# GpSimd's subtraction for the low part of a frame unit's weights as four instructions of 128x256

**Profiler page.** How to read it: one execution, slowest core, us unless ns; L and a number is a source line. 1 busy time by engine, 2 the same in 40 slices (tenths; PEclk the granted TensorE clock), 3 DMA queues, 4 the chain that set the end, 5 groups by cost and what they waited for, 6 DMA issues and landing times. The chain is left out here.

```text
span 918.4 us, 15619 instructions; the slowest of 8 cores (915.4 to 918.4 us)
## 1 busy us (share of the span) xinstructions
PE 883.2 (96%) x6160; PEld 741.2 (81%) x6160; DVE 518.4 (56%) x1070; ACT 396.7 (43%) x935; POOL 310.2 (34%) x250
## 2 busy tenths in 40 slices
PE   5899999999999999999999999999999999999997
PEld 3567878887888788788878887887878889999996
DVE  5373576358446725763583467258533422398886
ACT  6236442735274354527442743554273411233323
POOL 3743433145143314331450433143303000055553
PEclk9999999999999999999999999999998999999999
DMA  8303002000211200020002102000204828789993
GB/s 248 124 23 116 24 24 92 24 24 24 92 34 37 89 27 25 24 92 24 25 24 92 46 25 92 24 24 1 70 1 144 273 92 278 272 278 325 317 323 111
DMA packets 21848, 91.91 MB, mean 100 GB/s; under 512 B 3088, under 2 KB 4368, under 8 KB 16016
## 3 DMA queue, kind: packets, MB, share of 16 engines
q1 hardware_dynamic: 21776, 90.92, 29.8%
HBM read 90.38 MB, written 0.52 MB: 99 GB/s over the span
## 5 line engine op out<-in xcount | busy, mean ns | idle before, releaser
L305 PE MATMUL psum<-n_hi,w_hi 128*128 128x512 f32 x512 | 232.1, 453 | 14.4 <-DVE n_lo L1171 10.2
L305 PE MATMUL psum<-n_hi,w_lo 128*128 128x512 f32 x512 | 203.5, 397 | 0.0
L305 PE MATMUL psum<-n_lo,w_hi 128*128 128x512 f32 x512 | 203.4, 397 | 0.0
L305 PEld LDWEIGHTS psum<-n_hi,w_hi 128*128 128x128 f32 x512 | 97.9, 191 | 29.7 <-issue 15.4
L305 PEld LDWEIGHTS psum<-n_hi,w_lo 128*128 128x128 f32 x512 | 96.8, 189 | 23.7
L305 PEld LDWEIGHTS psum<-n_lo,w_hi 128*128 128x128 f32 x512 | 98.0, 191 | 12.6 <-issue 2.6
L250 POOL TENSOR_TENSOR w_lo<-w_raw,w_hi 128x1024 fp32r<-128x1024 f32 x31 | 78.7, 2539 | 81.5 <-ACT w_hi L244 81.5
L558 ACT ACTIVATE R<-psum 64x256 f32<-64x256 f32 x96 | 36.3, 378 | 134.5 <-PE psum L519 133.8
L270 PE MATMUL psum<-n_own,wo 128*128 128x130 f32 (+1 forms) x640 | 82.2, 277 | 1.9 <-DMA wo<-w_own 1.9
L1379 PEld LDWEIGHTS psum<-scratch,ring 128*128 128x128 f32 x704 | 81.8, 190 | 2.0 <-issue 0.5
L1379 PE MATMUL psum<-scratch,ring 128*128 128x130 f32 x704 | 82.2, 275 | 0.3 <-DVE scratch L1525 0.3
(11 more groups left out here) (254 smaller groups left out, 1565.6 us busy)
## 6 DMA issues: line engine op xcount, KB each, us to landing
ring<-w_tail SPq DMA_DIRECT2D x45, 1024.0 KB, 6.8
wo<-w_own SPq DMA_DIRECT2D x40, 512.0 KB, 6.0
w_raw<-w_frame SPq DMA_DIRECT2D x32, 512.0 KB, 3.4
scratch<-x_t SPq DMA_DIRECT2D x16, 256.0 KB, 8.6
x_own<-x_t SPq DMA_DIRECT2D x1, 520.0 KB, 12.4
nfw<-norm_f SPq DMA_DIRECT2D x1, 512.0 KB, 3.2
out<-scratch SPq DMA_DIRECT2D x2, 256.0 KB, 2.2
taps<-ffn_conv SPq DMA_DIRECT2D x1, 66.0 KB, 3.4
```

Of the source, the lines that this page charges most:

```text
L305: mm = pe.matmul(gemm_bank[half], w[U % 2][:, k, :], a[:, k, halves(half)], start=(k == 0 and j == 0), stop=(k == KB - 1 and j == 2))
```

**Old kernel.**

| | before |
|---|---|
| time, median of 3 runs | 920.5 us (919.6 to 921.15) |
| profiled execution | 920.16 us |
| its span, slowest core | 918.4 us (cores 915.4 to 918.4) |
| PE busy | 883.2 us (96%) |
| DVE busy | 518.4 us (56%) |
| ACT busy | 396.7 us (43%) |
| POOL busy | 310.2 us (34%) |
| w_lo subtraction L250 on POOL | x31, 78.7 us, mean 2539 ns, median 2413 ns, 2373 to 3217 ns |
| masking L730 on POOL, 128x512 | x48, 60.6 us, mean 1270 ns, median 1164 ns |
| convolution tap L283 on DVE, 128x512 | x48 for nv and x48 for nk, medians 752 and 744 ns, longest 2776 and 2637 ns |
| idle time of PEld's L519 put down to DVE L692 | 3.3 us, 7 times |

**Computes.**

```python
n1 = rmsnorm(x, norm1_w[l])
h = n1 @ w_in[l]
dn_qkv, dn_a, dn_b, dn_gate, sb_qkv, gate_logits = jnp.split(h, SPLIT_IDX, axis=-1)
dn_qkv = jax.nn.silu(causal_dwconv(dn_qkv, dn_conv_w[l]))
...
sol = lax.linalg.triangular_solve(L, rhs, left_side=True, lower=True, unit_diagonal=True)
```

**Patch.** The one subtraction over 128 x 1024 elements becomes four over 128 x 256 each, in order; the last one signals. Nothing else differs. The function is also called once on VectorE, for the first unit.

```diff
             if U >= 2:
                 pool.wait_ge(gemm_halves, 2 * U - 2)
-            pool.tensor_tensor(w_lo[U % 2][:, :, :], w_raw[U % 2][:, :, :],
-                               w_hi[U % 2][:, :, :].bitcast(F32), ALU.subtract).then_inc(lo_split, 1)
+            for k in range(0, KB, 2):
+                last = pool.tensor_tensor(w_lo[U % 2][:, k:k + 2, :], w_raw[U % 2][:, k:k + 2, :],
+                                          w_hi[U % 2][:, k:k + 2, :].bitcast(F32), ALU.subtract)
+            last.then_inc(lo_split, 1)
```

**Effect.** New time over old: 1.0019, so close to no change.

The changed kernel took 923.4 us against 921.14 us for the kernel before (medians of 17 executions each); the ratio is 1.0019 with a 95% interval of 1.0011 to 1.0028, so about 1.7 us slower. The profiled execution took 922.14 us, its slowest core's span is 920.4 us, and the granted clock of TensorE is that of before (0.994 of full speed as the median of each die, against 0.994 and 0.993).

The account below looks back on a forecast made before the run. TensorE was taken to bound the middle of the span; four pieces delay the masking it waits for by about 0.1 to 0.2 us per head, times 7, 0.7 to 1.4 us: 921.5 us, range 919.7 to 926.0.

Parts of the forecast that it names:

- within 0.2%: Outcome band for the whole kernel: time within 0.2% of the kernel before, chance 0.61.
- slower: Outcome band for the whole kernel: slower than the kernel before by over 0.2%, chance 0.30.
- That one product per head waits for GpSimd's masking: Last triangular level, 7 heads: weight load waits for the masking behind the subtraction, not VectorE's tile; 0.48 us idle.
- The fixed cost of the pieces: GpSimd's subtraction: four pieces 2.62 us against 2.42 us whole; 0.1 to 0.2 us later per head, 0.7 to 1.4 us.
- That the other 24 subtractions have room: Subtractions not right ahead of the masking TensorE waits for: microseconds of room.
- Turns between GpSimd and VectorE an instruction at a time: Overlapping taps and GpSimd work alternate by instruction; with pieces the tap gets in between, GpSimd's total unchanged.
- That TensorE gains nothing from VectorE being done earlier: With pieces VectorE's taps finish earlier, but TensorE, the bound in mid-span, gains nothing from that.
- The strongest way to slower: Late masking lets a tap get ahead of it: about 0.55 us more per head, 5.3 us in all, 925.8 us.

**Why the prediction was right, and where it was off.**

The main cause of the measured outcome: GpSimd's four pieces take 0.41 us more than the whole subtraction (2.83 against 2.42 us undisturbed), and in each of 7 heads the masking of the triangular solve's last level stands right behind them in GpSimd's order, with TensorE waiting for it. With pieces in those 7 subtractions alone, 24 left whole, the heads moved from 83.8 to 84.2 us apart and the kernel took 939.95 us against 936.99 us. With the masking issued one slot earlier, ahead of the subtraction, the four pieces left the heads at 83.6 us apart, where whole subtractions left them too. A gain of about 1.2 us at the start of the projection pays part of it back. Net +1.7 us. The prediction had 921.5 us, +1.0 us over the 920.5 us then known for the kernel before, with a range of 919.7 to 926.0 us; the measured 923.4 us (ratio 1.0019) lies within it, close to the edge between "within 0.2%" and "slower".

Point by point:

- That one product per head waits for GpSimd's masking, although the profile put the wait down to VectorE: right. That product's weight load started 0.07 us after the masking's end in both kernels, and its idle time grew from 0.48 to 0.89 us with the pieces. The prediction did not say how much of the 0.48 us was the masking's doing: with the masking early, 0.36 us of it stayed. As the wait was already above this ordinary length, the delay of 0.41 us was passed on in full, and the sum did not suffer.
- The fixed cost of the pieces, 0.1 to 0.2 us per head, 0.7 to 1.4 us in all: the term that was sized too low. Measured, 0.41 us per head, 2.9 us in all. The estimate of 656 ns for a piece was read off a line through multiplications with float32 output at 130 and 512 columns (414 and 1149 ns); a piece of the subtraction took 739 ns, four 2.96 us, 2.83 us with their overlaps of 0.04 us. The error lies in mixing two kinds of instruction: that line gives 2.13 us for 1024 columns, where the whole subtraction was known to take 2.41, so estimated pieces were set against a measured whole. The same line's part that does not depend on size is 0.16 us; three more of these less three overlaps of 0.04 us make 0.37 us, close to the measured 0.41. Whether the subtraction is slower per column for its operation or for its output type, no run tested.
- That the other 24 subtractions have room: right for the loss. With pieces in those alone the heads stayed 83.75 us apart.
- Turns between GpSimd and VectorE an instruction at a time, with GpSimd's total unchanged: right. The tap that had taken 1.99 us takes 1.04 us, it runs between the second and third piece instead of ahead of the masking, and from nv product to masking's end the stretch grew by 0.41 us, the same as the undisturbed subtraction. The Trainium skill, "SBUF — State Buffer", section "Who interferes with whom", says that a VectorE instruction with two SBUF inputs contends with a GpSimd instruction that reads SBUF, for ports that one of them holds exclusively, and that one with at most one SBUF input does not contend (outside VectorE's 2-port performance modes). The trace agrees: the taps read two SBUF tiles and wait, while the subtract on VectorE that reads one SBUF tile and PSUM took 0.69 us beside the last piece, against 0.67 us before.
- That TensorE gains nothing from VectorE being done earlier: this step failed. It holds in the heads, but not in the first projection, which the prediction did not look at. There VectorE, busy for 10.8 of the 11 us from 54 to 65 us, fell behind: three taps took 5.38 us behind a GpSimd instruction of 2.85 us, and one 2.63 us, and TensorE's weight load for a small product of the decays then stood idle 1.42 us for VectorE's chain. With pieces these taps took 4.08 and 0.77 us, and that idle time went away. TensorE's own rows put the whole gain at this one wait. Core 0, the kernel before, where the first nv product starts at 54.18, and the kernel after, where it starts at 54.64 (L1073 is the former L1071, L1080 the former L1078):

```profile
66.69 0.68 PE L1071 MATMUL psum<-identf,scratch 32*128 32x32 f32 x8
...
74.11 0.39 PE L1078 MATMUL psum<-nsk,ones 128*128 128x64 f32 x2
```

```profile
67.15 0.68 PE L1073 MATMUL psum<-identf,scratch 32*128 32x32 f32 x8
...
73.33 0.39 PE L1080 MATMUL psum<-nsk,ones 128*128 128x64 f32 x2
```

  Ahead of the wait nothing has moved (12.51 us after the first nv product in both); behind it TensorE is 1.24 us sooner (18.69 instead of 19.93), and the next head's nv product 1.23 us (66.88 instead of 68.11). With pieces only in the seven subtractions ahead of the masking the gain is missing (68.1 to 68.2 us on all 8 cores), with pieces only in the other 24 it is there (66.9 us).
- The strongest way to slower, a tap that gets ahead of the masking: did not occur, but by a hair. The masking started at 211.64, the tap at 211.65, and waited for it (1.69 us instead of 0.74 to 0.75). Counted from the nv product, the masking started 0.88 us later than before (4.92 instead of 4.04) and the tap 0.22 us earlier (4.93 instead of 5.15). In the prediction a tap ahead of the masking was put at 0.55 us more per head; no run shows that price.

So it was luck that the total came out near: two misses of opposite sign, +2.9 us instead of +1.0 and -1.2 us instead of 0, partly cancelled.

**What to carry to other kernels.**

Cutting an instruction of an engine that is "34% busy" is not free: look for what stands behind it in that engine's own order and whether a busier engine waits for that; there the whole fixed cost appears once per turn. Where two engines exclude each other for the length of an instruction, shorter pieces shorten the wait of the other (here VectorE's longest tap fell from 2.78 to 1.81 us), so cut where the other engine is the bound, and keep whole (or reorder) where the cut one is. Moving the masking ahead of the subtraction, into GpSimd's idle time, took the loss away and left the gain: with the pieces, 0.9967 (0.9954 to 0.9979) of the time before. And price an added instruction by the fixed part of its own kind, checked against the whole instruction that the trace already has.

**What the runs showed of the hardware.**

- A GpSimd subtraction of two SBUF tiles took 739 ns at 128x256 and 2413 ns at 128x1024 (medians): 2.18 ns per column and about 0.18 us that do not depend on size, of which back-to-back instructions hide 0.04 us, so each extra instruction cost 0.14 us.
- With GpSimd's next piece already at hand, a VectorE tap that was waiting still got its turn between two pieces. Two of the four pieces have a tap's turn ahead of them: the first and third last 0.44 us longer than the others.

The four pieces as the timeline of the kernel after has them:

```profile
207.97 1.18 POOL L251 TENSOR_TENSOR w_lo<-w_raw,w_hi 128x256 fp32r<-128x256 f32 x1
...
209.11 0.74 POOL L251 TENSOR_TENSOR w_lo<-w_raw,w_hi 128x256 fp32r<-128x256 f32 x1
...
209.81 1.17 POOL L251 TENSOR_TENSOR w_lo<-w_raw,w_hi 128x256 fp32r<-128x256 f32 x1
...
210.94 0.73 POOL L251 TENSOR_TENSOR w_lo<-w_raw,w_hi 128x256 fp32r<-128x256 f32 x1
```
